# A decoder layer on eight cores: load order, result tiles and output projection of the last stage

## The diff under test

The slabs and the convolution chains get another order. The load queue becomes a fourth simulated engine, with each load's wait as its condition. w_out's pieces move to other places: two into the first slab's buffer, two into the half of q that is dead after iteration 15. The gate's broadcast moves from the first slab's buffer to h's. The closing stage's rows (WO, EW, NMN, SQ, FO) are ordered by the simulation too; eight halves need only the first 512 tokens. The residual tile takes x in place in vT, in the halves where z lay, four tiles deep: sum, squares, scaling and output use that one tile. The transpose bank becomes bank 7 of one eight-bank buffer, so the sums of the second group use bank 7, and the second pointwise group uses banks 6 and 7.

```diff
-         ("A", 2), ("M", 5), ("A", 3), ("M", 6), ("G", 7), ("M", 7), ("C", 0), ("C", 1), ("C", 2), ("C", 3)]
+SLABS = [("G", 0), ("G", 1), ("K", 0), ("Q", 0), ("M", 0), ("A", 1), ("G", 2), ("A", 0), ("Q", 1), ("M", 1),
+         ("G", 3), ("M", 2), ("G", 4), ("V", 0), ("M", 3), ("Q", 2), ("Q", 3), ("G", 5), ("G", 6), ("M", 4),
+         ("A", 2), ("M", 5), ("A", 3), ("M", 6), ("G", 7), ("C", 3), ("C", 2), ("C", 0), ("M", 7), ("C", 1)]
-CHAINS = [(0, 0), (1, 0), (0, 1), (1, 1)] + [(r, 2) for r in range(2, 6)] + [(6, 0), (7, 0), (6, 1), (7, 1)]
+CHAINS = [(0, 0), (1, 0), (0, 1), (1, 1), (2, 2), (4, 2), (3, 2), (6, 2), (5, 2), (7, 0), (7, 1)]
...
+        return 6 + row[1] % 2 if row[0] == "PW" and row[1] >= 8 else ring["next"] % 4
...
         if k == "WO":
-            return [("W", 7), ("VB", 0), ("late",)]
+            banks = [("VB", 0)] if n == 0 else [("EW", n - 3)] if n >= 3 else [
+                free_of(ring["last"][b]) for b in (2 * n - 2, 2 * n - 1) if b in ring["last"]]
+            return banks + [("PW", 7), ("W", 7 if n < 8 else 15)] + [("wout", kc) for kc in range(KC)]
+        if k == "EW":
+            return [("WO", n), ("bc",)] + ([("PW", 15)] if n >= 4 else []) + ([("FO", n // 2 - 4)] if n >= 8 else [])
+        if k == "NMN":
+            return [("EW", 2 * n + 1)] + ([("FO", n - 2)] if n >= 2 else [])
+        if k == "SQ":
+            return [("NMN", n)] + ([("FO", n - 2)] if n >= 2 else [])
+        if k == "FO":
+            return [("SQ", n), ("bc2",)]
...
+            fin[("bc",)], where[("bc",)] = clock[eng] + 8.0, "dma"
...
-    wout_at = [o_qT + i * 4096 for i in range(4)] + [o_wb + i * 4096 for i in range(6)] + [o_P] + \
-              [o_hT + i * 4096 for i in range(5)]
+    wout_at = [o_g0, o_g0 + 4096] + [o_qT + i * 4096 for i in range(4)] + [o_P] + \
+              [o_wb + i * 4096 for i in range(6)] + [o_hT + i * 4096 for i in range(3)]
...
+    def tile_at(t, lo, n):
+        b = t % 4
+        return A(vT, ((b % 2) * 4 + lo // 512) * T + (b // 2) * 512, [[T, n // 512], [1, 512]])
...
             e.wait_ge(d_gs, 16)
-            e.wait_ge(s_unit, last_unit[0] + 1)
+            e.wait_ge(s_unit, n_unit)
             e.dma_start(out=gate_bc[:, :], in_=bass.AP(gsc_d, 0, [[0, 128], [1, D]])).then_inc(d_gb, 16)
+            e.wait_ge(s_pw, 8)
+            for t8 in range(2):
+                e.dma_start(out=tile_at(t8, 0, D), in_=xs_d.ap()[t8 * 128:(t8 + 1) * 128, :]).then_inc(d_xt[t8], 16)
...
             def wout_load(kc):
-                if kc < 4:
-                    e.wait_ge(s_S, 32)
-                elif kc < 10:
-                    e.wait_ge(s_unit, slot_last[(kc - 4) // 2] + 1)
-                elif kc == 10:
+                if kc < 2:
+                    e.wait_ge(s_unit, last_unit[0] + 1)
+                elif kc < 6:
+                    e.wait_ge(s_S, 16 if kc < 4 else 32)
+                elif kc == 6:
                     e.wait_ge(s_Pb, 128)
+                elif kc < 13:
+                    e.wait_ge(s_unit, slot_last[(kc - 7) // 2] + 1)
                 else:
                     e.wait_ge(s_unit, n_unit)
...
+                elif kind == "EW":
+                    n = row[1]
+                    t8, hf = n // 2, n % 2
...
+                    if n == 0:
+                        e.wait_ge(s_unit, n_unit)
+                        e.wait_ge(d_gb, 16)
+                    e.wait_ge(s_wo, n + 1)
...
+                    for n2 in range(2):
...
+                        e.tensor_tensor(out=tm[:, n2 * 512:(n2 + 1) * 512], in0=psf[:, base + n2 * 512:base + (n2 + 1) * 512],
                                         in1=gate_bc[:, cs], op=ALU.mult).then_inc(s_r, 1)
+                    e.wait_ge(d_xt[t8 % 4], 16 * (t8 // 4 + 1))
...
+                elif kind == "FO":
...
+                    e.wait_ge(s_sd4, t8 + 1)
+                    e.reciprocal(out=sd[:, i2:i2 + 1], in_=sd[:, i2:i2 + 1]).then_inc(s_og, 1)
...
+                    e.scalar_tensor_tensor(out=tile_at(t8, 0, D), in0=tile_at(t8, 0, D), scalar=nmean[:, i2:i2 + 1],
+                                           in1=rows(lng_bc, 0, D), op0=ALU.add, op1=ALU.mult).then_inc(s_og, 1)
```

More of the change, by code:

```diff
@@ L62, in units_of @@
     return [(typ, idx, ci, tg) for ci in range(2) for tg in range(2)]
[L65 to L71, removed]
+PE_US = dict(unit=3.46, V=1.78, M=1.02, Gs=0.83, S=1.05, TP=0.46, PV=0.45, LS=0.45, PW=1.73, WO=6.9)
+ACT_US = dict(unit=0.5, V=0.4, Gs=0.2, c0=1.14, E1=1.7, E2=1.3, EV=0.91, LT=1.03, MU=0.55, SD=0.6,
+              Z=0.75, SQ=2.4)
+DVE_US = dict(glu=0.6, gsa=0.18, gsb=0.17, MX=0.74, NM=0.14, DN=0.15, RD=0.1, Y=0.34, VA=0.6, VB=0.6, VR=3.35,
+              TS=0.6, TM=0.6, W=0.75, mred=0.1, tap=1.2, half=0.65, EW=2.8, NMN=0.25, FO=5.4)
+TABLE_US, HOP, STEP, MB_US, X_US = 1.28, 0.35, 0.18, 3.1, 13.0
+TABLE = dict(Gs="exp", Gb="exp", E1="exp", A="silu", C="silu", Z="silu", SD="sqrt", SQ="sqrt")
 def stage_order():
     fin, where = {}, {}
-    order = dict(pe=[], act=[], dve=[])
-    clock = dict(pe=0.0, act=0.0, dve=0.0)
+    order = dict(pe=[], act=[], dve=[], dma=[])
+    clock = dict(pe=0.0, act=0.0, dve=0.0, dma=X_US)
     units = FIRST + SECOND + BURST + THIRD + [u for s_ in SLABS[NRES:] for u in units_of(s_)]
@@ L113, in needs @@
         if k == "pe":
-            return [("load", slab_of[row[1]])] if slab_of[row[1]] >= NRES else []
+            return [("slab", slab_of[row[1]])] if slab_of[row[1]] >= NRES else []
+        if k == "slab":
+            return [("done", row[1] - NWB)] if row[1] >= NRES + NWB else []
+        if k == "wpw":
+            return [("PV", 31)]
+        if k == "wout":
+            kc = row[1]
+            if kc < 2:
+                return [("done", 0)]
+            if kc < 6:
+                return [("S", 15 if kc < 4 else 31)]
+            return [("E2", 31)] if kc == 6 else [("done", piece_after[kc])]
         if k == "act":
@@ L147, in needs @@
             c, tg = SUMS[n]
-            return [("Y", 31)] + [t_ for t_ in taps_done(c) if t_[3] in (2, tg)] + ([("LS", n - 2)] if n >= 2 else [])
+            return [("Y", 31), ("glu", 7, 1), ("gsb", 7)] + [t_ for t_ in taps_done(c) if t_[3] in (2, tg)] + ([("LS", n - 2)] if n >= 2 else [])
         if k == "LS":
-            return [("LT", n)] + ([free_of(ring["last"][3])] if 3 in ring["last"] else [])
+            return [("LT", n)]
         if k == "MU":
@@ L174, in ready @@
             at = max(at, fin[d] + lag)
-        if row[0] in ("pe", "PW"):
+        if row[0] == "pe" or row[0] == "PW" and row[1] < 8:
             prev = ring["last"].get(next_bank(row))
@@ L195, in us_of @@
             return PE_US[k]
+        if eng == "dma":
+            return MB_US if k == "wout" else 2 * MB_US
         if eng == "act":
@@ L204, in stage_order @@
     chains = [dict(r=r, p=p, j=1) for r, p in CHAINS]
-    todo["pe"] += [("PW", n) for n in range(8)] + [("WO", 0)] + [("PW", n) for n in range(8, 16)]
+    todo["pe"] += [("PW", n) for n in range(8)]
+    piece_after = {}
+    for si in range(len(SLABS) - NWB, len(SLABS)):
+        slot = (NADA + si - NRES) % NWB
+        piece_after[7 + 2 * slot] = piece_after[8 + 2 * slot] = si
+    piece_after.update({kc: len(SLABS) for kc in range(13, KC)})
+    ahead = sorted(range(KC), key=lambda kc: (piece_after.get(kc, -1), kc))
     c0_rows = [("c0", 0, 0), ("c0", 1, 0), ("c0", 0, 1), ("c0", 1, 1)] + [("c0", r, 2) for r in range(2, 8)]
@@ L210, in stage_order @@
         pe=[todo["pe"], [("S", i) for i in range(32)], [("TP", i) for i in range(32)], [("PV", i) for i in range(32)],
-            [("LS", n) for n in range(16)]],
+            [("LS", n) for n in range(16)], [("PW", n) for n in range(8, 16)], [("WO", n) for n in range(16)]],
         act=[[("act", u) for u in units if u[0] not in ("Ga", "M")], c0_rows] +
@@ L246, in stage_order @@
             state["table"] = table_of(row)
-        if row[0] in ("pe", "PW"):
+        if row[0] == "pe" or row[0] == "PW":
             bk = next_bank(row)
-            ring["prev"][row] = ring["last"].get(bk)
-            ring["last"][bk] = row
             ring["bank"][row] = bk
-            ring["next"] = bk + 1 if row[1] not in BANKS else 0
+            if row[0] == "pe" or row[1] < 8:
+                ring["prev"][row] = ring["last"].get(bk)
+                ring["last"][bk] = row
+                ring["next"] = bk + 1 if row[1] not in BANKS else 0
         clock[eng] = start + us
-        fin[row] = clock[eng]
+        fin[row] = clock[eng] + (2.0 if eng == "dma" else 0.0)
         where[row] = eng
@@ L258, in stage_order @@
             left[si] -= 1
-            if left[si] == 0 and NRES <= si < len(SLABS) - NWB:
-                fin[("load", si + NWB)] = max(clock[eng] + 2.0, fin[("load", si + NWB - 1)]) + SLAB_US
-                where[("load", si + NWB)] = "dma"
+            if left[si] == 0:
+                fin[("done", si)], where[("done", si)] = clock[eng], "pe"
         if row == ("pe", units[-1]):
```

(84 more changed lines are left out.)

129 lines of the change are left out of this document (61 added, 68 removed).

## What the kernel has to compute

```python
c_act = jax.nn.silu(c)
mod = (c_act @ w_ada + b_ada)[:, None, :]
shift, scale, gate = jnp.split(mod, 3, axis=-1)
h = x * (1.0 + scale) + shift
q, k, v, g_attn, glu_a, glu_b, g_conv = jnp.split(h @ w_in, SPLIT_POINTS, axis=-1)
y_attn = banded_sink_attention(q, k, v, rel_bias, sinks) * jax.nn.silu(g_attn)
# conformer_conv: GLU, causal depthwise conv (width 31), LayerNorm over channels, silu, u @ w_pw + b_pw
y_conv = conformer_conv(glu_a, glu_b, ...) * jax.nn.silu(g_conv)
y = jnp.concatenate([y_attn, y_conv], axis=-1) @ w_out
x = layer_norm(ALPHA * x + gate * y, ln_g, ln_b)
```

## Baseline

| | before |
|---|---|
| time, median of 3 runs | 737.02 us (736.05 to 737.41) |
| profiled execution: its time, the slowest core's span | 736.93 us, 735.4 us |
| spans of the eight cores | 731.5 to 735.4 us |
| busy: TensorE products, VectorE, ScalarE | 76%, 69%, 39% |
| granted TensorE clock, mean of the slowest core | 0.95 |
| the chain that ended last: TensorE, DMA, VectorE | 58%, 29%, 4% |

### Profiler output for the unedited kernel

How to read it: one execution, slowest core, us unless ns; L and a number is a source line. 1 busy time by engine, 2 the same in 40 slices (tenths; PEclk the granted TensorE clock), 3 DMA queues, 4 the chain that set the end, 5 groups by cost and what they waited for, 6 DMA issues and landing times.

```text
span 735.4 us, 11565 instructions; the slowest of 8 cores (731.5 to 735.4 us)
## 1 busy us (share of the span) xinstructions
PE 558.4 (76%) x3817; PEld 289.6 (39%) x3874; DVE 507.0 (69%) x779; ACT 288.9 (39%) x679; POOL 58.6 (8%) x96
## 2 busy tenths in 40 slices
PE   0111105679999999989999999999971889999990
PEld 0111102244444546745455555554430334444440
DVE  4000001017999999999999999999998824877774
ACT  1111101136216631288768748895535310311211
POOL 5101112001010000000000000011020000000000
PEclk9999998679999999999999999999995889999995
DMA  8999999949376374421327477199999903443421
GB/s 138 188 188 191 183 185 186 206 136 163 64 122 109 58 116 81 82 41 29 62 54 116 67 121 128 32 94 83 161 151 201 214 14 115 171 172 115 171 115 57
DMA packets 18202, 89.78 MB, mean 122 GB/s; under 512 B 4288, under 2 KB 5472, under 8 KB 9568
## 3 DMA queue, kind: packets, MB, share of 16 engines
q0 software_dynamic: 12816, 76.58, 58.0%
q1 hardware_dynamic: 5328, 12.46, 5.4%
HBM read 139.00 MB, written 8.79 MB: 201 GB/s over the span
## 4 chain that ended last, share of the span: by engine, by line
PE 58%; DMA 29%; DVE 4%; issue 4%; ACT 3%; POOL 0%; DVEq 0%; POOLq 0%; ACTq 0%
PE psf L603 49%; DMA wb<-wada 19%; DMA woutb<-wout 6%; DMA wb<-wslabs 5%; PE psf L722 2%; PE psf L673 2%; PE psf L756 2%; DVE vT L1013 2%; PE psf L616 1%; PE psb L743 1%; PE psf L731 1%; ACT P L868 1%; DVE mx L1021 1%; ACT Pb L880 1%; POOL woutb L547 0%
## 5 line engine op out<-in xcount | busy, mean ns | idle before, releaser
L1013 DVE SCALAR_TENSOR_TENSOR vT<-uT,cpk,vT 128x512 f32<-128x512 f32 (+1 forms) x360 | 309.7, 925 | 4.2 <-ACT vT L856 2.8
L603 PE MATMUL psf<-hT,wb 128*128 128x512 bf16 (+1 forms) x1306 | 258.6, 349 | 5.1 <-DMA wb<-wslabs 2.7
L603 PEld LDWEIGHTS psf<-hT,wb 128*128 128x128 bf16 x1344 | 115.8, 97 | 131.6 <-issue 3.2
L603 PE MATMUL psf<-chl,wb 128*128 128x2 bf16 x768 | 23.4, 164 | 105.2 <-DMA wb<-wada 105.2
L956 DVE COPY mtmp<-psf 128x2 f32<-128x2 f32 x16 | 2.5, 159 | 127.2 <-PE psf L603 127.2
L807 ACT ACTIVATE hT<-xst,modT,s1T 128x640 bf16<-128x640 f32 (+1 forms) x32 | 26.8, 868 | 126.7 <-DVE s1T L961 86.6
L603 PE MATMUL psf<-woutb,yTa 128*128 128x512 bf16 x252 | 61.8, 387 | 6.9 <-DMA woutb<-wout 5.5
L603 PEld LDWEIGHTS psf<-chl,wb 128*128 128x128 bf16 x768 | 22.3, 101 | 110.0 <-issue 109.0
L603 PE MATMUL psf<-woutb,sgcT 128*128 128x512 bf16 x251 | 60.1, 379 | 0.3
L927 ACT ACTIVATE sq<-r,nmean 128x2048 f32<-128x2048 f32 x8 | 16.0, 2006 | 111.2 <-DVE nmean L1118 111.2
L868 ACT ACTIVATE P<-psf,nm 128x160 f32<-128x160 f32 x128 | 48.5, 391 | 21.5 <-DVE nm L1030 21.2
(11 more groups left out here) (105 smaller groups left out, 603.0 us busy)
## 6 DMA issues: line engine op xcount, KB each, us to landing
wb<-wada POOLq DMA_DIRECT2D x24, 1024.0 KB, 21.9
wb<-wslabs POOLq DMA_DIRECT2D x19, 1024.0 KB, 12.1
woutb<-wout POOLq DMA_DIRECT2D x16, 512.0 KB, 31.2
xt<-xs SPq DMA_DIRECT2D x8, 1024.0 KB, 5.8
out<-o POOLq DMA_DIRECT2D x8, 1024.0 KB, 4.1
xst<-xT POOLq DMA_DIRECT2D x8, 640.0 KB, 26.2
xst<-xT POOLq DMA_DIRECT2D x8, 512.0 KB, 24.2
wres<-wslabs POOLq DMA_DIRECT2D x2, 1024.0 KB, 31.3
```

What stands on the lines that cost most here:

```text
L603: ins = e.matmul(out, lhsT=l, rhs=r, start=(i == 0), stop=(i == len(pairs) - 1))
L1013: e.scalar_tensor_tensor(out=acc[:, lo:lo + n], in0=ub[:, 2 + j + lo:2 + j + lo + n], scalar=cpk[:, C_CW + r * 31 + j:C_CW + r * 31 + j + ...
```

## Forecast, written ahead of the run

TensorE was taken to set the end: 5.5, 1.2, 2 and some 3 us returned (11.7 us), less about 2.3 us for in-place scaling and some 3 us for new waits, net about 6.5 us: 730.5 us, range 718 to 745.

## Measured

Run time went down by 0.84%.

The change took 730.71 us (median of four, 730.13 to 731.54) against 736.53 us before (now the median of four), a ratio of 0.9916 (95% interval 0.9903 to 0.9928): 5.8 us faster by the medians, 6.2 us by the two profiled spans (735.4 and 729.2 us). Timed again beside the last experiments it took 729.03 us against 733.17, a ratio of 0.9937 (0.9921 to 0.9954). Medians are over all runs of a kernel, while ratios leave out the few runs in which one die's granted clock was lower and the time longer.

What follows compares the result with a forecast made beforehand.

Steps and rivals of the forecast that it cites:

- the wait for w_out: Before the first output half: TensorE's 5.5 us of waiting for w_out's last piece would be returned.
- the earlier norm: Before the first norm: convolving chunk 6 whole would free VectorE for some 3 us.
- 3 us set aside for new waits: Allowance against the gain: some 3 us for new waits, on two PSUM banks and on the gate.
- the low clock: In the first output half: an estimated 2 us of TensorE's low clock would be returned.
- w_out in time: At the load queue's end: four of sixteen w_out pieces leave, so w_out no longer holds the first half; 5.5 us and 2 us return.
- Eight output halves beside the second norm: Around the second norm: eight output halves would run beside it; TensorE's 1.2 us wait for the second half's gating would return.
- Chunk 6 whole, the norm 3 us earlier: Before the first norm: chunk 6 convolved whole, not in two 754 ns halves per tap, frees VectorE for some 3 us.
- In place at the end: Behind the last product: scaling may begin only after the squares, formerly beside it, adding about 2.3 us.
- The gate: the danger: Before the gate's use: its last slab comes next to last, about 531 us; scatter took 76.8 us, broadcast 12.5 us more.
- the strongest way to a slower time: Scatter keeps 76.8 us, gate ready about 620 us, TensorE stops after three halves: about 747 us; chance of slower 0.27.

Runs made afterwards that it cites:

- the last experiments: Last slab's load ahead of w_pw, with w_out's pieces and the orders, in the kernel before: 728.94 us; that load behind w_pw in the changed kernel: 729.29 us.

## Review

### Why the prediction was right, and where its reasons were not

The time came out at 730.71 us where 730.5 us had been forecast, but that it fits so closely is in part luck. On the slowest core the two largest terms, the wait for w_out and the earlier norm, brought 5.1 us where 8.5 had been counted, and one mechanism that was forecast did not happen. The gap was closed by 3 us set aside for new waits that did not come and by 1.0 us that no term had.

**The main cause.** The change is faster because the first half of the output projection starts earlier, by 6.1 us on the slowest core and by 4.7 to 8.9 us on the others. Two things held it before and both come earlier: the landing of w_out's last pieces, and the first norm, behind which the first pointwise group runs. Before, w_out's landing held this half on seven of eight cores, so by these waits an earlier norm alone would have gained little; on the slowest core TensorE stood 5.5 us for it and then worked the half at the low clock, 8.6 us instead of 6.9. In the change no core waits for w_out or for a late slab, and the first pointwise group starts 5.7 us earlier in the mean of the eight cores, 1.4 us on the slowest.

Three parts are enough: the kernel before with w_out's pieces moved, the slabs and chains reordered and the last weight slab's load ahead of w_pw's took 728.94 us where the whole change took 729.03 us beside it (ratio 0.9937 both). The pieces moved alone gave 0.9968, half of that gain. The orders give the other half, but only with the last slab in time: the new order puts its load behind w_pw's, and the orders alone gave 1.0066 (TensorE waited 4.0 to 8.2 us for that slab and then still for w_out). Pieces and orders together gave 1.0003, with the slab landing 21.0 to 23.3 us after its issue and TensorE waiting 2.3 to 4.7 us for it. With the load put ahead of w_pw's it lands in 8.2 to 10.8 us. In the kernel before it stood there already; the third part keeps what the old order had.

**w_out in time: right, but smaller, and not sufficient.** The prediction counted 5.5 us for the wait and 2 us for the low clock, and gave them to four pieces that leave the end of the queue. Only two of them leave the seven that went out behind the last slab's products; the other two leave a group that went out just ahead of the last slab's load. The wait did end, and the clock gave back 1.7 us, but 1.8 us of waiting for the first gating took the wait's place, so 3.7 us came back. With the pieces moved alone, every core's first half then waited for the norm. The step that was incomplete is taking the queue's end by itself: the slabs ahead of it share the load engines, one of them was late before (TensorE waited 1.7 to 5.9 us for it on five cores), and the sum had no term for that.

**Eight output halves beside the second norm: wrong.** They do not run there in the changed kernel. One half stands ahead of the second pointwise group, as before. The 1.2 us counted for this did come back, for another reason: the second half, of the first 512 tokens, need not wait for the last gating of the others. Where seven halves did run first, with the old orders put back into the changed kernel, the time was 740.48 us, ratio 1.0098; there the norm came later too, but the stretch from the first output half to the last product alone was 128.7 us instead of 124.7, so the early halves hid nothing.

**Chunk 6 whole, the norm 3 us earlier: the size was fair, the reason unproved.** With w_out's pieces moved and every slab in time, the new orders of slabs and chains start the first pointwise group 3.1 us earlier in the mean of the cores. But VectorE's taps only shrank from 309.7 to 305.9 us; on the slowest core they now go on between the norm's steps until 560.7 us, where before they were done by 552.5, which suggests that part of the norm's lead is work put behind its start. Slabs and chains were never tried apart, so the share of chunk 6 is open.

**In place at the end: right, and a little small.** 2.3 us were forecast; the end behind the last product grew from 17.2 to 19.8 us, 2.6 us. With the scaling written to a tile of its own it was 18.0 us, so 1.8 us are shown to be the in-place form, and the time was 727.09 us against 729.03 on the same chip. The new closing stage as it stands brings no net gain: it ends 2 us later behind the last product than the three parts without it, and has 1.2 us less of a gap in front.

**The gate: the danger did not come.** The forecast kept 76.8 us as the strongest way to a slower time. That was the longest of the eight cores; others took 22.3 to 66.4 us in the same execution. In the change the 8 KB scatter took 46.2 us and the broadcast 4.7 us on the slowest core, and the gate lay ready 12.8 us before its first use. The 3 us set aside for new waits were not spent on it.

**The sum on the slowest core.** The first output half starts 6.1 us earlier (590.68 to 584.62): 1.4 us from the norm, 3.7 us from a wait of 1.8 instead of 5.5 us, and 1.0 us in the first pointwise group, which ran at a granted clock of 0.91 instead of 0.85. The clock in the first output half gives 1.7 us and the gap 1.2 us; 2.6 us go back at the end. That is 6.4 us against 6.2 measured.

### What to carry to other kernels

When loads go out from one queue in a fixed order, a wait for the last of them is a question about the whole queue: move one load and look at once at which load is late next. Gains of parts in series do not add: here one part gained half, a second made the kernel slower by itself, and with a third, a load kept in its old place, the second gave the other half. A single 1 MB load behind 2.5 MB that is not wanted for another 60 us cost, by the two ratios, about as much as the whole change won. Read all cores, and not only the slowest: the slowest core showed a wait of 5.5 us for w_out, seven others mainly a later norm. Storage saved by working in place can put a pass behind another that it ran beside, and at the very end of a kernel that shows in full.

### What the runs showed of the hardware

A transfer of 8 KB in 2,048 separate words has no duration of its own. Over the cores of one execution it took 22.3 to 76.8 us before, 22.3 to 47.7 us in the change, and 20.9 to 53.4 us when started at the end of the weight stream in the kernel before, and it slows what runs beside it. Twenty microseconds of the kernel before, by windows (columns: busy us and count by engine, granted clock, DMA share, GB/s), with the scatter under way:

```profile
490.00:510.00 20.00, 19.89 (x112) 9.98 (x113) 19.65 (x34) 13.30 (x29) 4.24 (x8) 1.00 1.03 58
```

The same twenty of the change, with the scatter not yet started:

```profile
490.00:510.00 20.00, 19.32 (x99) 9.33 (x100) 19.56 (x23) 14.18 (x33) 2.64 (x5) 1.00 1.03 161
```

At the same share of busy time the engines move 58 GB/s in one and 161 GB/s in the other. Over the eight cores these 20 us show 30 to 58 GB/s before and 153 to 164 in the change; with only the scatter and what follows it held back in the kernel before, they show 129 to 170. On two cores of before the own scatter had ended at 499.2 us and the rate was low as well (32 and 47 GB/s), so what the scatters of other cores cost is not separated here. So a busy share alone does not tell whether loads run well. The Trainium skill, page "DMA: Bandwidth & Descriptors", section "Specifications", gives 512 B as the least transfer for line rate and says that below it the engine reads, modifies and writes. That is about the small transfer itself, and there the trace agrees: 8 KB in 20.9 us or more is 0.4 GB/s at most. No run here shows the mechanism by which it slows the others.
